# Sigmoid gates finished on ScalarE instead of VectorE in a one-core hybrid decoder layer

**Trace summary.** How to read it: one execution, slowest core, us unless ns; L and a number is a source line. 1 busy time by engine, 2 the same in 40 slices (tenths; PEclk the granted TensorE clock), 3 DMA queues, 4 the chain that set the end, 5 groups by cost and what they waited for, 6 DMA issues and landing times.

```text
span 938.2 us, 11727 instructions
## 1 busy us (share of the span) xinstructions
PE 877.9 (94%) x4406; PEld 513.2 (55%) x4406; DVE 468.2 (50%) x842; ACT 217.5 (23%) x345; POOL 136.6 (15%) x168
## 2 busy tenths in 40 slices
PE   2899999999989899999999999999999999898887
PEld 2666788988867576588553444344344433333333
DVE  2541555448797877733754344344434424343325
ACT  3442332335334443403110000000000000000330
POOL 1100211304233011613000000000000000000000
PEclk9999999999999999999999999999999999999999
DMA  9977765510332204452889999999999999999996
GB/s 310 352 261 247 258 224 180 195 75 13 113 108 90 90 0 176 164 232 93 355 348 413 420 421 422 421 421 421 422 421 422 422 422 421 423 421 422 422 416 271
DMA packets 67630, 275.05 MB, mean 293 GB/s; under 512 B 8756, under 2 KB 29756, under 8 KB 40452
## 3 DMA queue, kind: packets, MB, share of 16 engines
q1 hardware_dynamic: 61940, 264.41, 71.5%
q0 software_dynamic: 3952, 9.19, 2.6%
q10 hardware_dynamic: 1696, 0.87, 0.4%
HBM read 263.71 MB, written 14.70 MB: 297 GB/s over the span
## 4 chain that ended last, share of the span: by engine, by line
PE 39%; SPq 20%; DMA 3%; DVE 2%; ACT 1%; issue 1%; DVEq 0%
SPq L447 16%; PE ps L1130 12%; PE ps L731 7%; PE ps L1149 7%; PE ps L1104 4%; DMA arena<-in_w_expert_down 3%; SPq L455 3%; PE ps L938 1%; PE ps L930 1%; PE ps L1114 1%; ACT slot_r L1534 1%; PE ps L1139 1%; PE ps L894 1%; PE ps L914 1%; PE ps L1217 1%
## 5 line engine op out<-in xcount | busy, mean ns | idle before, releaser
L1130 PE MATMUL ps<-arena,hT 128*64 128x512 f32 x1024 | 229.1, 597 | 5.6 <-DMA arena<-in_w_expert_up 4.9
L1130 PEld LDWEIGHTS ps<-arena,hT 128*64 128x64 f32 x1024 | 69.8, 137 | 147.2 <-issue 132.8
L2064 DVE TENSOR_SCALAR hT<-hT 128x256 f32<-128x256 f32 x32 | 9.4, 294 | 238.6 <-ACT hT L1519 238.6
L1149 PE MATMUL ps<-arena,hT 128*64 128x512 f32 x512 | 116.9, 599 | 12.2 <-DMA arena<-in_w_expert_down 12.1
L731 PE MATMUL ps<-slot_r,xs_r 128*128 128x512 f32 x320 | 106.2, 404 | 0.8 <-issue 0.6
L731 PE MATMUL ps<-xs_r,slot_r 128*128 128x512 f32 x320 | 101.5, 398 | 4.4 <-ACT arena L1393 1.8
L731 PE MATMUL ps<-slot_r,hT_r 128*128 128x512 f32 x224 | 88.1, 394 | 0.0
L731 PEld LDWEIGHTS ps<-slot_r,xs_r 128*128 128x128 f32 x320 | 77.4, 262 | 11.1 <-issue 2.9
L1149 PEld LDWEIGHTS ps<-arena,hT 128*64 128x64 f32 x512 | 34.1, 137 | 73.9 <-issue 58.6
L731 PEld LDWEIGHTS ps<-xs_r,slot_r 128*128 128x128 f32 x320 | 58.1, 188 | 19.9 <-issue 3.3
L1515 ACT ACTIVATE hT<-ps,slot_rstd 128x512 f32<-128x512 f32 x32 | 22.0, 687 | 200.8 <-PE ps L1104 200.8
(11 more groups left out here) (304 smaller groups left out, 1087.3 us busy)
## 6 DMA issues: line engine op xcount, KB each, us to landing
arena<-in_w_expert_gate SPq DMA_DIRECT2D x64, 1024.0 KB, 24.7
arena<-in_w_expert_up SPq DMA_DIRECT2D x64, 1024.0 KB, 26.8
arena<-in_w_expert_down SPq DMA_DIRECT2D x32, 2048.0 KB, 29.4
xn<-in_w_ada SPq DMA_DIRECT2D x16, 1024.0 KB, 4.9
arena<-in_w_in SPq DMA_DIRECT2D x12, 1024.0 KB, 8.1
arena<-in_w_ada SPq DMA_DIRECT2D x8, 1024.0 KB, 12.2
arena<-in_w_branch_gate SPq DMA_DIRECT2D x4, 2048.0 KB, 8.5
xs<-in_x SPq DMA_DIRECT2D x8, 512.0 KB, 8.1
```

Source lines behind the costliest of these rows:

```text
L1130: mm = pe.matmul(ps[64 * h:64 * h + 64, 2, :], xeT[:, xb, k, CAP * j:CAP * (j + 1)], w_gu(b)[:, :, k, 256 * h:256 * h + 256], start=(k == ...
L1149: mm = pe.matmul(ps[64 * h:64 * h + 64, 4, :], hhT[:, f % 2, 64 * (f // 2):64 * (f // 2) + 64], w_dn(b)[:, f, h * CH:(h + 1) * CH], start= ...
```

**Old kernel.**

| | before |
|---|---|
| median of 3 runs | 943.56 us (942.84 to 945.4) |
| profiled execution, its time | 940.12 us |
| profiled execution, its span | 938.2 us |
| TensorE matmuls (PE), busy | 877.9 us, 94% |
| TensorE weight loads (PEld), busy | 513.2 us, 55% |
| VectorE (DVE), busy | 468.2 us, 50% |
| ScalarE (ACT), busy | 217.5 us, 23% |
| GpSimd (POOL), busy | 136.6 us, 15% |
| HBM traffic over the span | 297 GB/s |

**Computes.**

```python
h = rms_norm(x, g_norm_mix[l]) * (1 + scale1) + shift1
proj = h @ w_in[l]                        # q, k, v of both branches
...
o_dil = dilated_attention(qa, ka, va)     # three windows, mixed by softmax denominators
o_sb = stick_breaking_attention(qb, kb, vb)   # 4 heads, strictly causal
g_dil, g_sb = jnp.split(jax.nn.sigmoid(h @ w_branch_gate[l]), 2, axis=-1)
merged = g_dil * (o_dil @ w_branch_dil[l]) + g_sb * (o_sb @ w_branch_sb[l])
x = x + gate1 * (merged @ w_out[l])

h2 = rms_norm(x, g_norm_ffn[l]) * (1 + scale2) + shift2
y = hierarchical_moe(h2, ...)             # 32 SwiGLU experts, top-2 of one group
x = x + gate2 * y
```

**Modification.** Three things change. The finish of a gate, 1/(1+exp(-x)), moves from VectorE (add, reciprocal) to ScalarE as exp(-ln(1+exp(-x))), two passes in place over `gT`. The four transfers of the third set of adaLN biases are issued by the queue that loads the weights, not by ScalarE's. On TensorE, the first stick-breaking product `sb_z(0)` is put ahead of the last values of the dilated attention.

```diff
+        def load_bias(eng, r):
+            for j in range(4):
+                lo = 2048 * r + CH * j
+                eng.dma_start(modr[32 * j:32 * j + 32, :],
+                              b_ada[0:1, lo:lo + CH].to_broadcast([32, CH])).then_inc(bias_in, 16)
...
@@ sync (weight queue)
                 sp.dma_start(ada_slot, ada_rows[:, n % KC, lo:lo + 2048]).then_inc(ada2_in, 16)
+                if n == KC + 3:
+                    sp.wait_ge(mod_out, 16)
+                    sp.wait_ge(gates_kept, 1)
+                    load_bias(sp, 2)
...
@@ tensor
             gate(8)
+            sb_z(0)
             values(2 * NT - 1)
             out_transposes(2)
-            sb_z(0)
             gate(9)
...
@@ scalar
-            load_bias(1)
+            load_bias(act, 1)
...
-                if u == KC + 2:
-                    act.wait_ge(mod_out, 16)
-                    act.wait_ge(gates_kept, 1)
-                    load_bias(2)
...
+            def gate_finish(f):
+                act.wait_ge(gate_exp, f + 1)
+                link(act.activation(gT[:, f, :], gT[:, f, :], ACT.Ln, bias=1.0))
+                act.activation(gT[:, f, :], gT[:, f, :], ACT.Exp, scale=-1.0).then_inc(gate_ok, 1)
...
                 if s >= NT + 1:
                     mix_exp(s - NT - 1)
+                gate_finish(s)
             gate_exp_(8)
...
             split_sp(0)
+            gate_finish(8)
+            gate_finish(9)
             for h in range(NH):
...
                     split_sp(h + 1)
+                    gate_finish(10 + 2 * h)
                 sb_store(h)
...
                     gate_exp_(11 + 2 * h)
+                    gate_finish(11 + 2 * h)
...
@@ vector
-            def gate_finish(f):
-                dve.wait_ge(gate_exp, f + 1)
-                link(dve.tensor_scalar(gT[:, f, :], gT[:, f, :], 1.0, None, ALU.add))
-                dve.reciprocal(gT[:, f, :], gT[:, f, :]).then_inc(gate_ok, 1)
...
-                if s < 2 * NT - 1:
-                    gate_finish(s)
...
-            gate_finish(2 * NT - 1)
             for h in range(NH):
                 sb_args(h)
-                for f in (8, 9):
-                    gate_finish(2 * h + f)
```

More of the change, by code:

```diff
@@ L1276, in _ @@
             act.dma_start(c_in[:], c[0].rearrange("(p k) -> p k", k=KC)).then_inc(c_ld, 16)
[L1277 to L1281, removed]
             for g in range(4):
```

**Estimate beforehand.** TensorE, nearly always busy before about 390 us, could win only 9.4 us of waits; the expert-weight stream follows. Expected back: 3.4 + 2.2 + 0.4 = 6.0 us, giving 937.5 us, range 934.5 to 941.5.

**Outcome.** About level: a run takes 0.32% more time than it did.

| | before | after |
|---|---|---|
| median of 18 runs each | 942.93 us (941.08 to 948.02) | 947.01 us (944.18 to 949.34) |
| ratio, with its 95% interval | | 1.0032 [1.0018, 1.0045] |
| profiled execution: time, span | 940.12, 938.2 us | 944.18, 942.4 us |
| mean granted TensorE clock of that execution | 0.999 | 0.989 |
| first issue of expert weights, in the profiled execution | 388.18 us | 392.95 us |

The change made the kernel slower: by 0.32% by the ratio, whose interval lies clear of 1, and by 4.1 us between the two medians. (The ratios of this document are not quotients of the medians shown beside them; the two differ by up to 0.15%.) VectorE lost 50 us of work and ScalarE gained 19 us. From the first expert load to the end of the span the profiled executions took 550.0 us before and 549.5 us after, so the stream of expert weights is the same; the 4.8 us are lost ahead of it.

The account below looks back on a forecast made before the run.

Parts of the forecast that it names:

- VectorE's gate finish stands behind most of TensorE's waits: Before about 390 us: VectorE's 64.3 us of gate finishing delays work ScalarE awaits, behind most of TensorE's 9.4 us of waits.
- 3.4 of the 4.3 us in front of the transposes: TensorE's transposes wait 4.3 us for the softmax exponentials; 3.4 us of that was expected back.
- ScalarE pays two passes of 0.6 us into mostly idle time: On ScalarE: two more passes of about 0.6 us per gate, some 19 us over 16 gates, into mostly idle time.
- 2.2 us come back in the first stick-breaking head: TensorE's 1.8 us wait for a freed bank and one 0.7 us stick-breaking wait come back nearly whole, 2.2 us.
- What TensorE gains or loses ahead of the expert weights reaches the end: TensorE gains before about 390 us reach the end almost one for one, since first expert loads wait for TensorE events.
- The bias transfers move 0: Moving the bias transfers changes the time by 0, as TensorE has no long wait in that stage.
- the early product 0.4 us: The earlier first stick-breaking product on TensorE gains 0.4 us; its logarithms must still wait for the last values.
- The other side: ScalarE's passes, queued ahead of softmax exponentials and weight split, restore about 1 us per several steps: 943.5 us; same 0.15.

**Why the prediction was wrong.**

The forecast was 937.5 us, faster by 6 us; measured were 947.01 us against 942.93, ratio 1.0032 [1.0018, 1.0045], slower.

The main cause is the place of the two new passes in ScalarE's in-order queue: behind a small exponential that itself waits 5.2 us for VectorE, and ahead of the softmax exponentials that TensorE waits for; and, in the first stick-breaking head, ahead of the last weight split. With only the first order mended (the gate finished ahead of that small exponential, into ScalarE's idle time) the kernel took 942.72 us, 4.3 us less than the changed kernel, ratio 0.9985 [0.9968, 1.0001] against the kernel before. With the split put ahead of the finishes of gates 8 and 9 as well it took 939.69 us, ratio 0.9961 [0.9945, 0.9978]. So the change is a gain once its order is mended; its order made it slow.

Point by point:

- *VectorE's gate finish stands behind most of TensorE's waits.* This step failed. The gate finish took 64.3 us of VectorE's time, but not the time that mattered. In the steps with the two long waits for the softmax exponentials, the row maxima ended late because of one small operation that a weight subtraction on GpSimd stretched: in the first to 3.53 us before and after, in the second to 1.44 us before and 2.50 after, each time until the subtraction ended. That subtraction follows ScalarE, not VectorE's gate finish, so taking the finish away moved nothing there. The time taken off VectorE became idle time: its waits for TensorE's transposes, 10.4 us in all from 100 to 460 us before, came to 34.6 us after. That 3.4 of the 4.3 us in front of the transposes would come back was wrong; at full clock the chain to the transposes grew by 1.19 us in each of the last two steps.
- *ScalarE pays two passes of 0.6 us into mostly idle time.* The price was right, 0.62 and 0.63 us. But an engine that runs in order is idle for something: its 5.2 us of idle time lay ahead of the small exponential, and the passes were queued behind it. Of their 1.25 us, 1.19 us went straight into the chain.
- *2.2 us come back in the first stick-breaking head, from the wait for a freed gate bank and that of the values.* Not so. Here the gate finish did stand in the way, as forecast: stretched by GpSimd's two subtractions of 4.7 us, it held VectorE for 8.0 us, and the stick-breaking arguments began 6.7 us after their product had ended. But with the finish gone, VectorE met the same subtractions with work that others wait for. They started 2.4 us later against the same products, and stretched two mask additions from 0.56 and 0.29 us to 4.41 and 4.52 us. The wait of the values grew from 0.7 to 2.2 us and that for the bank fell from 1.8 to 0.4, together 2.5 us before and 2.6 after. With both orders mended the values waited no more and the bank 1.8 us as before, so 0.7 of the 2.2 us came back. A page of the Trainium skill, "SBUF — State Buffer", section "SBUF: two separate sides", says that GpSimd and those operations of VectorE that run in a two-port mode, or read two inputs from SBUF while GpSimd reads SBUF too, share one pair of ports which whoever starts first holds for a whole instruction. The trace agrees: the first mask addition ends at 307.89 us, about where the first of GpSimd's two subtractions, begun at 302.89 us, is done, and the 3.35 us reciprocal, with one input, ran beside GpSimd unstretched.
- *What TensorE gains or loses ahead of the expert weights reaches the end.* Right: from the first expert load to the end it was 550.0 us before and 549.5 us after.
- *The bias transfers move 0, the early product 0.4 us.* The first was right as far as can be seen: with both of these parts undone the kernel took 946.78 us, ratio 1.0041 [1.0015, 1.0067], no better than with them. No run undid the early product alone, so its 0.4 us is neither borne out nor refuted.
- *The other side: a wait of about 1 us put back in each of several steps, 943.5 us.* This was the true mechanism, and its size in each step was right (1.19, 1.19 and 1.49 us at full clock, in the last two steps of the loop and the first stick-breaking head). It was taken as cancelling a gain, and most of that gain was not there.

The forecast also left out the granted clock. The execution of before that was read ran at 0.999 and took 940.12 us, below all 18 executions of the comparison; 48 further ones of the kernel before had means of 0.994 and 0.993 in two sets, and the 18 of the changed kernel 0.990. In the profiled execution after, the clock fell from 2.4 to 1.2 GHz during the 3.85 us stop in step 6 of the eight-step loop and again behind the 2.16 us stop of the values; the transposes behind the first took 1.97 us instead of 1.09, the values behind the second 3.79 instead of 2.37. How much of the 0.32% is the clock and how much the chain was not settled. For the chain: with the waits of TensorE filled with matmuls in both kernels, in one execution of each at full clock up to the expert weights, it was longer by 3.9 us in three places, and the first expert load came 2.15 us later. For the clock: over 12 executions each these two filled kernels took 945.87 and 945.19 us, only 0.7 us apart, where the unfilled ones are 4.1 us apart; and the seven of the 48 executions of the kernel before whose mean clock was 0.988 to 0.990 took 943.16 to 948.24 us, median 947.21, as long as the changed kernel at 0.990. The record leans to the clock for the larger part; no run shows it.

**What to carry to other kernels.**

Moving work to an idle engine is free only in the slot where it is idle: read what ended that idle time, and queue the new work ahead of that wait, not behind it. Before taking work off an engine, ask whether its next critical operation was late because of that work or because of something that stays; here it was GpSimd's subtraction, and what the freed engine ran into it next was on the critical path. Take the clock of more than one execution before a forecast leans on one profile.

**What the hardware showed that was not expected.**

- GpSimd's subtraction of two 128x2048 operands (4.6 to 4.7 us) stretched an operation of VectorE on 128x4 values from 0.17 to 3.53 us, and a 128x128 addition from 0.29 to 4.52 us.
- The granted clock fell in some executions behind stops of TensorE of 1.8 us and of 2.65 us, and not in others behind the same stops. With the stop of 3.85 us in the changed kernel, and one of 3.8 us in the kernel with the bias transfers and the first product put back, it fell in both profiled executions.
- Matmuls added to the straight part of the program, 15 to 42 of them, brought a stop of 5.4 us some 400 us later, in a loop that was not touched, with nine more packets on the instruction queue (39 instead of 30). The Trainium skill, page "Runtime: NRT & Kernel Launch", section "Instruction fetch mechanics", says that a taken branch whose target is not among the pages of instructions that the engine holds has to fetch that page by DMA before execution can go on. The trace agrees in the packets and in the stop that has no releaser; that this is the cause was argued, not shown.
